# Neighbourhood attention in units of four rows by sixteen columns, with the second half's bias tables made between units of the first

### Which function is being tuned?

```python
row_start = jnp.clip(r - kh // 2, 0, rows - kh)            # kh = 8, rows = 16
col_start = jnp.clip(c - kw // 2, 0, GRID_W - kw)          # kw = 16, GRID_W = 64
col_ok = (c[None, :] >= col_start[:, None]) & (c[None, :] < col_start[:, None] + kw)
kband = jnp.take(k.reshape(B, rows, GRID_W, H, dh), row_idx, axis=1)
vband = jnp.take(v.reshape(B, rows, GRID_W, H, dh), row_idx, axis=1)
s = jnp.einsum('brqhd,brjkhd->bhrqjk', qg, kband).astype(jnp.float32) * (dh ** -0.5)
bias = rpb[:, idx_r, idx_c].astype(jnp.float32)
s = jnp.where(col_ok[None, None, None, :, None, :], s + bias[None], -jnp.inf)
p = jax.nn.softmax(s.reshape(B, H, rows, GRID_W, kh * GRID_W), axis=-1)
out = jnp.einsum('bhrqjk,brjkhd->brqhd', p, vband)
```

### Which lines change?

A unit is now 4 rows by 16 columns of queries, still 64 queries and still 32 units in all, against 32 columns by 8 rows of keys (256 keys, first and last row group) or by 11 rows (352 keys, the two inner row groups). The bias comes as raw rows of 48 columns for each of the 4 query rows, in 16 smaller DMAs instead of 4 for each half, and tables of three column kinds are made from it, with a row mask on top for the inner row groups. The queries are copied into unit order while they are scaled. The values are gathered into four column windows, by DVE for the first half and by POOL for the second. The first half's tables are made before the units (column masks by DVE, row mask by POOL). The second half's raw bias is copied out of PSUM before the units, and its tables are made by DVE in two lumps: the three column masks (768 elements a partition each) after unit 7, the row mask (2,304 elements a partition) after unit 10.

```diff
+Q_ROWS, Q_COLS, KEY_COLS = 4, 16, 32
+ROW_GROUPS, COL_GROUPS = ROWS // Q_ROWS, COLS_W // Q_COLS
+TABLE_ROWS, RAW_COLS = 12, 48
+KEY_ROW0, KEY_ROWS, TABLE_ROW0 = (0, 0, 4, 8), (8, 11, 11, 8), (4, 0, 0, 0)
+KEY_COL0, COL_KIND, KIND_AT = (0, 8, 24, 32), (0, 1, 1, 2), (16, 8, 0)
+TABLE = TABLE_ROWS * KEY_COLS
+KINDS = len(KIND_AT)
...
     def load_bias(self, sp, i):
 
         head = REL_R * RPB_W
         for p in range(2):
             for hh in range(2):
-                view = bass.AP(tensor=self.rpb.tensor, offset=i * (4 * head) + (2 * p + hh) * head,
-                               ap=[[1, COLS_W], [RPB_W, REL_R], [1, COLS_W]])
-                dst = self.bias[i][hh * COLS_W:(hh + 1) * COLS_W, p * self.n_bias:(p + 1) * self.n_bias]
-                sp.dma_start(dst.rearrange("p (r c) -> p r c", c=COLS_W), view).then_inc(self.raw_loaded, 16)
+                for rr in range(Q_ROWS):
+                    at = (4 * i + 2 * p + hh) * head + rr * RPB_W + RPB_PAD - Q_COLS
+                    view = bass.AP(tensor=self.rpb.tensor, offset=at, ap=[[1, Q_COLS], [RPB_W, TABLE_ROWS], [1, RAW_COLS]])
+                    first = hh * COLS_W + rr * Q_COLS
+                    dst = self.raw[i][first:first + Q_COLS, p * self.n_raw // 2:(p + 1) * self.n_raw // 2]
+                    sp.dma_start(dst.rearrange("p (r c) -> p r c", c=RAW_COLS), view).then_inc(self.raw_loaded, 16)
...
     def turn_bias(self, pe, i):
-        pe.wait_ge(self.flip_loaded, 32)
-        pe.wait_ge(self.raw_loaded, 64 * i + 64)
-        for n in range(4):
-            last = self.nc.tensor.matmul(self.core.bank(4 + n, 480), self.flip, self.bias[i][:, n * 480:(n + 1) * 480],
+        pe.wait_ge(self.flip_loaded, 48)
+        pe.wait_ge(self.raw_loaded, 256 * i + 256)
+        for n in range(3):
+            last = self.nc.tensor.matmul(self.core.bank(4 + n, 384), self.flip, self.raw[i][:, n * 384:(n + 1) * 384],
                                          start=True, stop=True)
...
+    def gather_v(self, engine, i, j):
+
+        v = self.tile(QKV2["v"] + i)[:, :, KEY_COL0[j]:KEY_COL0[j] + KEY_COLS]
+        part = self.windows[i][:, j * ROWS * KEY_COLS:(j + 1) * ROWS * KEY_COLS].rearrange("p (r c) -> p r c", c=KEY_COLS)
+        engine.tensor_copy(part, v).then_inc(self.gathered, 1)
...
     def take_bias(self, dve, own, i):
 
         vector = self.nc.vector
         dve.wait_ge(self.flipped, i + 1)
-        for n in range(4):
-            own.mark(vector.tensor_copy(self.bias[i][:, n * 480:(n + 1) * 480], self.core.bank(4 + n, 480)))
+        if i == 0:
+            for n in range(3):
+                raw = self.core.bank(4 + n, 384).rearrange("p (r c) -> p r c", c=RAW_COLS)
+                for kind, at in enumerate(KIND_AT):
+                    own.mark(vector.tensor_tensor(self.kind_of(self.edge[i], kind)[:, 8 * n:8 * n + 8, :], raw[:, :, at:at + KEY_COLS],
+                                                  self.col_mask(kind, P, 8, KEY_COLS), ALU.add))
+        else:
+            for n in range(3):
+                own.mark(vector.tensor_copy(self.raw[i][:, n * 384:(n + 1) * 384], self.core.bank(4 + n, 384)))
         own.join()
         dve.sem_inc(self.bias_ready, 1)
-        rows = self.bias[i].rearrange("p (r c) -> p r c", c=COLS_W)
-        own.mark(vector.tensor_tensor(rows, rows, self.edge.unsqueeze(1).to_broadcast([P, 2 * REL_R, COLS_W]), ALU.add))
+
+    def mask_rows(self, pool, i):
+
+        lines = KINDS * 2 * TABLE_ROWS
+        (self.nc.vector if i else self.nc.gpsimd).tensor_tensor(self.inner[i].rearrange("p (r c) -> p r c", c=KEY_COLS),
+                                     self.edge[i].rearrange("p (r c) -> p r c", c=KEY_COLS),
+                                     self.rows.unsqueeze(2).to_broadcast([P, lines, KEY_COLS]), ALU.add).then_inc(self.row_masked, 1)
+
+    def gpsimd(self, pool, pw, last):
+
+        pw.wait_product(pool, 1)
+        pool.wait_ge(self.bias_ready, 1)
+        self.mask_rows(pool, 0)
+        last[0].wait_product(pool, last[1])
+        pool.wait_ge(self.taken, self.all_taken)
+        pool.wait_ge(self.gathered, COL_GROUPS)
+        for j in range(COL_GROUPS):
+            self.gather_v(self.nc.gpsimd, 1, j)
+        pool.wait_ge(self.gathered, 2 * COL_GROUPS)
+        pool.wait_ge(self.row_masked, 1)
+
+    def mask_late(self, dve, own):
+
+        dve.wait_ge(self.taken, self.all_taken)
+        raw = self.raw[1].rearrange("p (r c) -> p r c", c=RAW_COLS)
+        for kind, at in enumerate(KIND_AT):
+            own.mark(self.nc.vector.tensor_tensor(self.kind_of(self.edge[1], kind), raw[:, :, at:at + KEY_COLS],
+                                                  self.col_mask(kind, P, 2 * TABLE_ROWS, KEY_COLS), ALU.add))
+        own.join()
...
     def scale_q(self, act, i):
 
         act.wait_ge(self.taken, self.all_taken - 2)
-        q = self.z[:, i * T:(i + 1) * T]
-        self.nc.scalar.activation(q, q, ACT.Copy, scale=NA_D ** -0.5).then_inc(self.q_ready, 1)
+        act.wait_ge(self.gated, 2)
+        q = self.z[:, i * T:(i + 1) * T].rearrange("p (r j c) -> p j r c", j=COL_GROUPS, c=Q_COLS)
+        to = self.queries[i].rearrange("p (j r c) -> p j r c", j=COL_GROUPS, c=Q_COLS)
+        self.nc.scalar.activation(to, q, ACT.Copy, scale=NA_D ** -0.5).then_inc(self.q_ready, 1)
...
-            s0 = row_start(r) * COLS_W
-            k = self.z[:, (QKV2["k"] + i) * T:(QKV2["k"] + i + 1) * T]
+            i, r, j = self.unit(n)
+            keys = self.tile(QKV2["k"] + i)[:, KEY_ROW0[r]:KEY_ROW0[r] + KEY_ROWS[r], KEY_COL0[j]:KEY_COL0[j] + KEY_COLS]
+            queries = self.queries[i][:, (COL_GROUPS * j + r) * COLS_W:(COL_GROUPS * j + r + 1) * COLS_W]
...
-                last = nc.tensor.matmul(core.ps[to, g // 2 * BANK:(g // 2 + 1) * BANK], q, k[rows, s0:s0 + BAND],
-                                        start=True, stop=True)
+                out = core.ps[to, g // 2 * BANK:g // 2 * BANK + self.keys(n)]
+                last = nc.tensor.matmul(out, queries[rows], keys[rows], start=True, stop=True)
...
-            for c in range(BAND // P):
+            out = (4 + r) * BANK + (4 * i + j) * COLS_W
+            if i and j == 0:
+                pe.wait_ge(self.out_gated, r + 1)
+            some = tiles(n)
+            for c, (at, count) in enumerate(some):
                 for g in range(4):
-                    vt = v[:, (first + c) * P + 32 * g:(first + c) * P + 32 * g + 32]
-                    at = (n % 2) * T + g // 2 * BAND + c * P + g % 2 * COLS_W
-                    last = nc.tensor.matmul(core.ps[32 * g:32 * g + 32, out:out + COLS_W], vt, pT[:, at:at + COLS_W],
-                                            start=(c == 0), stop=(c == BAND // P - 1))
+                    vt = (ROW_GROUPS * j + KEY_ROW0[r] // Q_ROWS + c) * P + 32 * g
+                    pt = (n % 2) * T + (g // 2 * len(some) + c) * P + g % 2 * COLS_W
+                    last = nc.tensor.matmul(core.ps[32 * g:32 * g + 32, out:out + COLS_W], self.v[i][0:count, vt:vt + 32],
+                                            pT[0:count, pt:pt + COLS_W], start=(c == 0), stop=(c == len(some) - 1))
...
-            for c in range(T // P):
-                at = (n % 3) * T + c * P
-                last = nc.tensor.transpose(core.bank(2, P, c * P), probs[:, at:at + P], core.ident[:, :])
+            some = tiles(n)
+            for p in range(2):
+                for c, (at, count) in enumerate(some):
+                    first = (n % 3) * T + p * self.keys(n) + at
+                    last = nc.tensor.transpose(core.ps[0:count, 2 * BANK + (p * len(some) + c) * P:2 * BANK + (p * len(some) + c + 1) * P],
+                                               probs[:, first:first + count], core.ident[:, :])
...
-            nc.scalar.activation(pT[:, (n % 2) * T:(n % 2 + 1) * T], core.bank(2, T), ACT.Identity).then_inc(self.pT_ready, 1)
+            width = 2 * -(-self.keys(n) // P) * P
+            nc.scalar.activation(pT[:, (n % 2) * T:(n % 2) * T + width], core.bank(2, width), ACT.Identity).then_inc(self.pT_ready, 1)
...
-            off = (row_start(r) - r + NA_KR - 1) * COLS_W
+            i, r, j = self.unit(n)
+            if j == 0 and r == 1:
+                dve.wait_ge(self.row_masked, i + 1)
+            table, keys = (self.inner if r in (1, 2) else self.edge)[i], self.keys(n)
             dve.wait_ge(self.scores_ready, n + 1)
             if n >= 3:
                 dve.wait_ge(self.p_turned, n - 2)
             for p in range(2):
-                at, c = (n % 3) * T + p * BAND, (n % 2) * 8 + p
-                first = p * self.n_bias + off
-                nc.vector.tensor_tensor_reduce(out=probs[:, at:at + BAND], in0=core.bank(p), in1=self.bias[i][:, first:first + BAND],
+                at, c = (n % 3) * T + p * keys, (n % 2) * 8 + p
+                first = (COL_KIND[j] * 2 + p) * TABLE + TABLE_ROW0[r] * KEY_COLS
```

(123 more changed lines are left out.)

1 line of the change is left out of this document (removed).

### What did one profiled run look like?

One profiled execution on the slowest core, in us unless ns is written; L12 is line 12 of the kernel. 1 busy time (PEld: TensorE's weight loads), 2 busy tenths in 40 slices (PEclk: granted clock), 3 DMA queues, 4 the chain that ended last, 5 costly groups with the idle time before them and its releaser, 6 DMA issues. The chain is left out here.

```text
span 3276.3 us, 43168 instructions
## 1 busy us (share of the span) xinstructions
PE 3194.9 (98%) x16024; PEld 2539.6 (78%) x16024; DVE 2128.7 (65%) x2677; ACT 1243.1 (38%) x2368; POOL 1578.4 (48%) x1676
## 2 busy tenths in 40 slices
PE   8999999999999999999999999999999999999998
PEld 6777887888888887877677688877768778788776
DVE  5444233866666668873855666759445988887888
ACT  4333123422222224323853645554345622322324
POOL 3222333566666653332044155644516267877884
PEclk9999999999999999999999999999999999999999
DMA  3010111111111111112012011134122211111114
GB/s 104 28 28 27 39 40 48 46 52 52 52 52 52 52 50 43 46 43 57 9 39 52 21 33 30 39 103 126 29 40 84 94 46 52 48 56 52 49 46 148
DMA packets 333891, 172.32 MB, mean 53 GB/s; under 512 B 78336, under 2 KB 325632, under 8 KB 333696
## 3 DMA queue, kind: packets, MB, share of 16 engines
q1 hardware_dynamic: 330352, 161.30, 17.4%
q10 hardware_dynamic: 3344, 8.39, 0.7%
HBM read 161.26 MB, written 8.39 MB: 52 GB/s over the span
## 5 line engine op out<-in xcount | busy, mean ns | idle before, releaser
L256 POOL TENSOR_TENSOR ff_lo<-ff_raw,ff_hi 128x256 fp32r<-128x256 f32 x242 | 228.5, 946 | 271.2 <-ACT ff_hi L235 261.9
L488 POOL TENSOR_TENSOR first_lo<-cf_raw,first_hi 128x256 fp32r<-128x256 f32 x242 | 240.0, 1005 | 116.0 <-ACT first_hi L481 114.9
L280 PE MATMUL psum_all<-h_hi,ff_hi 128*128 128x512 f32 x576 | 235.6, 409 | 9.6 <-DVE h_lo L731 3.7
L488 POOL TENSOR_TENSOR ff_lo<-ffp_raw,ff_hi 128x256 fp32r<-128x256 f32 x194 | 169.8, 881 | 142.9 <-ACT ff_hi L481 142.9
L280 PE MATMUL psum_all<-h_hi,ff_lo 128*128 128x512 f32 x576 | 226.5, 393 | 0.0
L280 PE MATMUL psum_all<-h_lo,ff_hi 128*128 128x512 f32 x576 | 226.1, 393 | 0.0
L247 POOL CAST ff_hi<-ff_raw 128x256 fp32r<-128x256 f32 x116 | 55.9, 482 | 320.5 <-PE psum_all L280 305.4
L481 ACT ACTIVATE first_hi<-cf_raw 128x256 fp32r<-128x256 f32 x242 | 100.1, 417 | 269.7 <-PE psum_all L527 253.2
L2680 DVE TENSOR_TENSOR x_resid<-x_resid,psum_all 128x1024 f32<-128x1024 f32 x112 | 136.8, 1221 | 93.4 <-PE psum_all L527 92.8
L256 POOL TENSOR_TENSOR out_lo<-out_raw,out_hi 128x256 fp32r<-128x256 f32 x120 | 117.4, 981 | 158.4 <-ACT out_hi L235 151.3
L527 PE MATMUL psum_all<-ff_hidden_hi,ff_hi 128*128 128x512 f32 x480 | 186.9, 389 | 3.8 <-DVEq L2687 2.7
(11 more groups left out here) (624 smaller groups left out, 9329.7 us busy)
## 6 DMA issues: line engine op xcount, KB each, us to landing
ff_raw<-w_in_dram SPq DMA_DIRECT2D x104, 256.0 KB, 2.9
cf_raw<-ffn_w_up_dram SPq DMA_DIRECT2D x82, 256.0 KB, 2.9
cf_raw<-ffn_w_down_dram SPq DMA_DIRECT2D x52, 256.0 KB, 2.7
ffp_raw<-w_up_dram SPq DMA_DIRECT2D x41, 256.0 KB, 2.7
ffp_raw<-w_down_dram SPq DMA_DIRECT2D x41, 256.0 KB, 2.7
out_raw<-w_out_dram SPq DMA_DIRECT2D x32, 256.0 KB, 2.7
out_raw<-w_in_dram SPq DMA_DIRECT2D x32, 256.0 KB, 2.9
out_raw<-ca_wo_dram SPq DMA_DIRECT2D x32, 256.0 KB, 2.7
```

The source lines that it names most:

```text
L256: self.nc.gpsimd.tensor_tensor(self.lo[slot][:, :], self.raw[raw][:, at:at + 2 * P], self.hi[slot][:, :].bitcast(F32), ALU.subtract).then_ ...
L280: last = self.nc.tensor.matmul(out[:, n:n + step], wt[slot][:, w], x[:, a], start=(k == 0 and m == 0), stop=(k == self.kts - 1 and m == 2))
L488: self.nc.gpsimd.tensor_tensor(lo, self.source(u, c), hi.bitcast(F32), ALU.subtract).then_inc(self.split_done, 1)
```

### What were the times without the change?

| | before |
|---|---|
| median of three runs, us | 3276.08 (3274.2 to 3278.11) |
| span of the profiled execution, us | 3276.3 |
| PE busy | 3194.9 us, 98% |
| DVE busy | 2128.7 us, 65% |
| ACT busy | 1243.1 us, 38% |
| POOL busy | 1578.4 us, 48% |
| PE busy, 1570 to 1640 us (units) | 70.0 of 70 us |
| DVE busy, same stretch | 60.8 us |
| ACT busy, same stretch | 64.6 us |
| POOL busy, same stretch | 0 us |

### Did it help?

Faster: a run takes 0.55% less time than it did.

The changed kernel takes 3256.8 us (median, 3254.01 to 3258.17), against 3275.14 us before (3273.79 to 3278.11): 18.3 us less, ratio 0.9945, 95% interval 0.9931 to 0.9959. The profiled execution took 3258.17 us and its span is 3256.4 us.

The account below looks back on a forecast made before the run. The prediction took a ring over two units and ACT to nearly tie as the bound; 22 us from shorter units plus 1 from fill and drain less 5 for lumps, about 18 us, gave 3258 us, range 3248 to 3266.

Parts of the forecast that it names:

- Units: The 32 repeating units: 1.75 us small and 2.15 large instead of 2.62, 62 us where 84 went, 22 less.
- fill and drain of the pipeline: Start and end of the pipeline of units: gives back about 1 us more.
- Lumps: Two pieces of mask work on DVE, 2,304 elements each: cost 2.6 us each, 5.2 in all.
- The part ahead of the units: Before the units: fewer flipped columns on PE and a bias 1 to 2 us late from 16 DMAs cancel.
- a ring over two units: Divide, PE's turn, weighing and scores, soft step: 5.21 us over two units; after, about 1.55 small, 2.05 large.
- ACT's work: Two exponentials and a copy per unit: 2.45 us before, about 1.6 small and 1.95 large after.
- the 8 that fit the ring: Forecast for two more PE matmuls per unit: if the ring sets the unit, about 8 us slower, 3264 us.

Follow-up runs that it names:

- the wide copy on ACT: Changed kernel with ScalarE's copy of the turned probabilities always 1,024 columns instead of 512 or 768: 3259.04 us, ratio 0.9954 to the kernel before.

### Why was the prediction right, and which of its steps was not?

The change saves 18.3 us because a unit has 256 or 352 keys in place of 512. This is the main cause, and one kernel shows it: with the new layout, queries, gathers and lumps kept and only the key count put back to 512, units were 2.63 us apart again, the stage was 97.7 us against 72.9 in the changed kernel and 92.7 before, and the kernel took 3278.95 us, no gain at all.

The prediction gave 3258 us, and 3256.8 was measured. Its terms, one by one:

- Units. It forecast that shorter units, with fill and drain of the pipeline, give 23 us. Without the lumps the stage was 68.6 us against 92.7: 24.1 us. Its unit times were 1.75 us for a small unit (256 keys) and 2.15 for a large one (352 keys); measured were 1.70 over four small units and 2.03 for large ones in steady state.
- Lumps (the masks of the second half's bias tables, which DVE adds in two pieces between units). It forecast 5.2 us, their length on DVE. They do last 2.69 and 2.55 us, but taking them out shortened the stage by 4.3 us. This is the mis-sized term, and two errors in it pull against each other. The first lump cost 0.85 us, so most of it is hidden: the timeline has PE turning half of the second half's values during it (1.10 us at 1578.35), a step that held the units up by about 1 us before the change. How much that turning hides was not tried by itself. The second lump cost the other 3.4 us, more than its length. The 1.81 us in which it leaves PE idle are followed by a granted clock of about 0.50, the lower of the two levels, 1.2 GHz, up to 1593.3 us. With idle matmuls put into the gaps behind the lumps the clock stayed at 1.00, 2.4 GHz, and the stage was 1.3 us shorter. The Trainium skill ("TensorE: Matmul & The Clock Gate", "What's actually happening") says that the array's clock is gated by how busy it has lately been; this trace agrees, with 0.50 after the gap and 1.00 with the gap filled.
- The part ahead of the units. It forecast that fewer flipped columns and more DMAs cancel. They cancel by half: each of the two flips of the bias rows on PE takes 1.2 us less (2.18 for 3.38), and PE waits 1.20 us for the 16 DMAs of the second half. The first score starts about 1.1 us earlier, counted from the eviction at about 1,278 us, far ahead of the stage, in both traces.
- The sum of these is 24.1 - 4.3 + 1.1 = 20.9 us. The median moved by 18.3, and the interval of the ratio, 13.4 to 22.6 us, holds both.

The step that was wrong is the first: that a ring over two units (DVE divides, PE turns the probabilities, weighs the values and makes new scores, DVE takes the soft step on those) and ACT's work nearly tie as the bound. It leaves out PE's own work in its program order, which held the units before the change and holds the large ones after it. Even before, the ring was a little short. The prediction read 2.36 us for soft and divide; from 1592.26 to the end of the divide below, at 1594.57, they take 2.31, so the ring came to 5.16 us over two units, 2.58 each, where PE's score, turns and weighing took 2.62 with no gap between them.

```profile
1593.69 0.88 DVE L1904 TENSOR_SCALAR na_scratch<-na_scratch,mx_na_col 128x512 f32<-128x512 f32 x2
```

After the change the same three steps on PE take 2.05 us of a large unit, again with no gap. When 0.49 us of PE work was added to each unit, large units grew by 0.49 us, and DVE waited 0.72 us for the scores in each: PE had nothing to hide the work in. The ring is close behind all the same, for PE's turn starts only 0.10 us after the divide that it waits for, and 0.04 is the shortest such distance in the trace. With 0.21 us added to ACT's copy large units took 2.05 us, against 2.03, so ACT had about 0.2 us of slack. In the small units the ring is the bound, as forecast: PE's steps sum to 1.56 us of 1.62, and each turn starts at the shortest distance behind its divide. ACT is next there, for 0.42 us more of it cost 0.25.

The total alone would have misled: adding the PE work made the kernel 7.2 us slower, close to the 8 that fit the ring, because the first sixteen units hid most of it. The forecast came out right all the same because every step on PE, on DVE and on ACT shrinks with the keys, and the three bounds lie within 0.2 us of each other in a large unit. The measured time could therefore not tell which of them held, and that the number came out although PE's order was left out is in part luck.

### What carries over to other kernels?

When several engines nearly tie, cut what all of them share (here the number of keys in a unit) rather than one engine's step, and find out which engine has no slack by adding a known amount of work to it and reading the steady period in the trace, not the total. That the period grows by all of it shows that this engine is full, not that the others have room. Price a lump of work put into one engine's order by what it uncovers on the others: part of it may hide, and the idle time that it leaves on PE can cost clock behind it (here about 1.3 us). Before moving such a lump to an engine that looks idle, look at what the two engines share, and read instructions one by one: a line of the timeline that merges two of them hides which one waited for what.

### What was not expected of the hardware?

VectorE's multiplications by a column, 0.62 us for a pair when POOL is idle, took 1.69, 1.89 and 3.35 us each while POOL added masks in SBUF; VectorE's reduction out of PSUM in the same stretch kept its 0.41 us. So moving 5.2 us of masks from VectorE to an idle POOL lengthened the stage by 2.1 us over the changed kernel. The Trainium skill ("SBUF — State Buffer", "SBUF: two separate sides") has a port pair that VectorE and POOL lock against each other: whoever starts first holds it for the whole instruction, and the other is blocked until then. The trace agrees: each of the three multiplications began while a POOL instruction of 1.82, 1.86 or 4.07 us ran and ended 0.15 us behind it.

PE's granted clock fell to half after an idle stretch of 1.81 us among the units, and, with the masks on POOL, around stretches of 1.94 and 3.07 us, but not after one of 1.24 us. The length of the gap alone does not decide. In the same trace of the changed kernel the clock stayed at 1.00 around 1.82 us without a matmul, from 1631.02 on; and with the wide copy on ACT it fell at about 1628 us, where the longest waits of PE had been two of 0.90 us.

What stays open is the rest of the lumps' price: 4.3 us less the clock's 1.3 leaves 3.0 us of 5.2 that show, and how much the turning of the second half's values hides of the first lump was not tried by itself. The medians differ by 9.4 us when the lumps are left out, more than twice what the stage shows. In the two profiled executions 5.1 us arise ahead of the eviction at about 1,278 us, up to which the two kernels do the same; why executions differ there is not known.
